# Attention values of two heads in one pass: unpadded V, both heads' probabilities as the moving operand, one PSUM bank per pair

### What does this kernel compute?

```python
p = rmsnorm(x, g_mix[l]) @ w_in[l]                 # q, k, v of A, B, C and three gates
o_b = neighborhood_attention(q_b, k_b, v_b, rpb)   # softmax(q k^T + bias) @ v, 8 heads of 64
o_c = dilated_attention(q_c, k_c, v_c, t5_c)       # the same form, 8 heads of 64
merged = g0 * (o_a @ w_br_a) + g1 * (o_b @ w_br_b) + g2 * (o_c @ w_br_c)
x = x + merged @ w_o
```

### What does the change do?

For B and C the stationary operand becomes the V of both heads side by side (128 columns, no zeros), and the moving operand the probabilities of both heads (512 columns). Of the 128x512 product only two 64x256 blocks are used: head 0 in the upper partitions and left columns, head 1 in the lower and right. Each pair takes a whole bank, 6 or 7 in turn. ScalarE and VectorE take the outputs out in every round from 3 to 10, one 64x256 block at a time, instead of two pairs at a time in rounds 4, 6, 9 and 10. The values of pair `s` wait for the outputs of pair `s-2` to have left their bank. The outputs of B get a tile of their own (`b_parts`); `nat` moves into the second half of `gate`, and the final output into the tile of branch C's q and k; the zeroing on GpSimd goes.

```diff
-OT_AT = {4: [(BC, 0)], 6: [(BC, 1)], 9: [(BB, 0)], 10: [(BB, 1)], 14: [(BA, 0), (BA, 1)]}
+A_TURNS_AT = 14
-        nat = sb("nat", [P, 4, 512])
+        b_parts = sb("b_parts", [P, 2, BLK, S], F32R)
-        vh, vl = hTh, hTl
+        vh, vl = (part[:, 0, :].rearrange("p (t c) -> p t c", t=TILES) for part in (hTh, hTl))
+        nat = gate[:, 1, :, :].rearrange("p t (n c) -> p (t n) c", n=2)
+        def o_bank(s):
+            return bank[6 + s % 2][:, :].rearrange("p (m q) -> p m q", m=2)
+        def n_split(l, s):
+            return l * 10 + s + 1
...
 # ScalarE, round j
-                        act.activation(map_columns(vh[:, :, :]), v_of_pair(j - 1), ACT.Copy).then_inc(v_hi, 1)
+                        act.activation(vh, v_of_pair(j - 1), ACT.Copy).then_inc(v_hi, 1)
-                        dst, src = o_parts(b2, half)[0], o_turns(b2, half)
-                        act.activation(dst, src, ACT.Copy, ...).then_inc(o_hi, 1)
+                    if 3 <= j <= 10:
+                        act.wait_ge(pv_done, l * 12 + j - 2)
+                        for m in range(2):
+                            rows = slice(m * DH, (m + 1) * DH)
+                            act.activation(turned((j - 3) // 4)[0][rows, (j - 3) % 4, :], o_bank(j - 3)[rows, m, :], ACT.Copy).then_inc(o_hi, 1)
...
 # TensorE, values(s) of B and C
-                        if b == BB and blk % 2 == 0:
-                            pe.wait_ge(o_split, l * 6 + blk // 2 + 1)
-                        if s == 0:
-                            pe.wait_ge(zeros_set, l * 2 + 2)
-                        for m in range(2):
-                            for kb in range(TILES):
-                                w = slice(kb * P, (kb + 1) * P)
-                                last = three(o_turns(b, blk // 2)[:, blk % 2, :], vh[:, m, w], vl[:, m, w], pTh[:, m, kb, :],
-                                             pTl[:, m, kb, :], m == kb == 0, m == kb == 1)
+                        if s >= 2:
+                            pe.wait_ge(o_split, n_split(l, s - 2))
+                        for kb in range(TILES):
+                            last = three(o_bank(s), vh[:, kb, :], vl[:, kb, :], pTh[:, :, kb, :], pTl[:, :, kb, :], kb == 0, kb == 1)
...
 # VectorE, end of round j
+                    if 3 <= j <= 10:
+                        hi, lo = turned((j - 3) // 4)
+                        dve.wait_ge(o_hi, l * 18 + 2 * (j - 2))
+                        for m in range(2):
+                            rows = slice(m * DH, (m + 1) * DH)
+                            r = dve.tensor_tensor(lo[rows, (j - 3) % 4, :], o_bank(j - 3)[rows, m, :], hi[rows, (j - 3) % 4, :].bitcast(F32), ALU.subtract)
+                        r.then_inc(o_split, 1)
```

More of the change, by code:

```diff
@@ L85 @@
 PER_SLOT = [sum(slot_of(u) == s for u in range(UNITS)) for s in range(SLOTS)]
-def map_columns(ap, other=False):
-    return bass.AP(ap.tensor, ap.offset + (DH if other else 0), [list(ap.ap[0]), [S - DH if other else S + DH, 2], [P, TILES], [1, DH]])
 def bcast(ap, n):
@@ L129, in build @@
         gate = sb("gate", [P, 2, TILES, D])
+        nat = gate[:, 1, :, :].rearrange("p t (n c) -> p (t n) c", n=2)
+        y_tiles = qkT[:, BC, :, :, :].rearrange("p a b s -> p (a b s)").rearrange("p (q c) -> p q c", q=4)
         bias = sb("bias", [P, 2, 2, TILES, S])
@@ L197, in build @@
             sem, ("ff_diag_ready", "ff_row_product", "ff_row_ready", "ff_ones_set", "half_copied", "summed", "a_scaled"))
-        pool_pow, rstd_ready, a_rstd_ready, half_set, setup_done, lam_step, bias_masked, zeros_set, ones_set = map(
-            sem, ("pool_pow", "rstd_ready", "a_rstd_ready", "half_set", "setup_done", "lam_step", "bias_masked", "zeros_set", "ones_set"))
+        pool_pow, rstd_ready, a_rstd_ready, half_set, setup_done, lam_step, bias_masked, ones_set = map(
+            sem, ("pool_pow", "rstd_ready", "a_rstd_ready", "half_set", "setup_done", "lam_step", "bias_masked", "ones_set"))
         def n_unit(l, u, i=0):
@@ L243, in n_bias, with a_turns, a_parts, turned @@
             return 16 * DEPTH * BLK + l * (16 * sum(per[q // 4] for q in range(s % 2, PAIRS, 2))) + 16 * sum(per[q // 4] for q in range(s % 2, s + 1, 2))
[L245 to L252, removed]
+        def a_turns(half):
+            return bank[7 - half][:, :].rearrange("p (a b) -> p a b", a=2)
+        def a_parts(half):
+            w = slice(4 + 2 * half, 6 + 2 * half)
+            return xTh[:, w, :], xTl[:, w, :]
+        def o_bank(s):
+            return bank[6 + s % 2][:, :].rearrange("p (m q) -> p m q", m=2)
+        def turned(b):
+            return {BC: (oTh[:, :, :], oTl[:, :, :]), BB: (b_parts[:, 0, :, :], b_parts[:, 1, :, :]),
+                    BA: (xTh[:, 4:8, :], xTl[:, 4:8, :])}[b]
+        def n_split(l, s):
+            return l * 10 + s + 1
         def v_of_pair(s):
-            return v[:, s // 4, :, s % 4 * P:s % 4 * P + P].rearrange("p t (m d) -> p m t d", m=2)
+            return v[:, s // 4, :, s % 4 * P:s % 4 * P + P]
         def product_banks(j):
@@ L346, in _ @@
             sp.wait_ge(out0_ready, 1)
-            sp.dma_start(out[0, 0:P, :], nat[:, 0:2, :].rearrange("p a b -> p (a b)")).then_inc(out_stored, 16)
+            sp.dma_start(out[0, 0:P, :], y_tiles[:, 0:2, :].rearrange("p a b -> p (a b)")).then_inc(out_stored, 16)
             sp.wait_ge(out1_late, 1)
-            sp.dma_start(out[0, P:S, 512:D], nat[:, 3, :]).then_inc(out_stored, 16)
+            sp.dma_start(out[0, P:S, 512:D], y_tiles[:, 3, :]).then_inc(out_stored, 16)
             sp.wait_ge(out_stored, 48)
@@ L410, in _ @@
                 pool.memset(ones, 1.0).then_inc(ones_set, 1)
-                for part in (vh, vl):
-                    pool.memset(map_columns(part[:, :, :].bitcast(F32), other=True), 0.0).then_inc(zeros_set, 1)
                 pool.wait_ge(a_mean, l + 1)
@@ L626, in _ @@
                             e.then_inc(exp_done, 1)
-                    for b2, half in OT_AT.get(j, []):
-                        if b2 == BA:
-                            act.wait_ge(o_turned, l * 2 + half + 1)
[L630 to L633, removed]
-                        dst, src = o_parts(b2, half)[0], o_turns(b2, half)
-                        act.activation(dst, src, ACT.Copy, **({"scale": params[:, l, SUBLN:SUBLN + 1]} if b2 == BA else {})).then_inc(o_hi, 1)
+                    if 3 <= j <= 10:
[3 more added lines that the diff above has]
+                            act.activation(turned((j - 3) // 4)[0][rows, (j - 3) % 4, :], o_bank(j - 3)[rows, m, :], ACT.Copy).then_inc(o_hi, 1)
+                    if j == A_TURNS_AT:
+                        for half in range(2):
+                            act.wait_ge(o_turned, l * 2 + half + 1)
+                            act.activation(a_parts(half)[0], a_turns(half), ACT.Copy, scale=params[:, l, SUBLN:SUBLN + 1]).then_inc(o_hi, 1)
                     for w in due[1:]:
@@ L649, in _ @@
             act.wait_ge(tail_rstd, 1)
-            act.activation(nat[:, 0:2, :].rearrange("p a b -> p (a b)"), gate[:, 1, 0, :], ACT.Copy, scale=tail_scale[:, 0:1]).then_inc(out0_ready, 1)
+            act.activation(y_tiles[:, 0:2, :].rearrange("p a b -> p (a b)"), gate[:, 1, 0, :], ACT.Copy, scale=tail_scale[:, 0:1]).then_inc(out0_ready, 1)
             act.wait_ge(x_times_g, 3)
             act.wait_ge(tail_rstd, 2)
-            act.activation(nat[:, 2, :], gate[:, 1, 1, 0:512], ACT.Copy, scale=tail_scale[:, 1:2]).then_inc(out1_early, 1)
+            act.activation(y_tiles[:, 2, :], gate[:, 1, 1, 0:512], ACT.Copy, scale=tail_scale[:, 1:2]).then_inc(out1_early, 1)
             act.wait_ge(out1_early, 1)
-            act.dma_start(out[0, P:S, 0:512], nat[:, 2, :]).then_inc(out_stored, 16)
+            act.dma_start(out[0, P:S, 0:512], y_tiles[:, 2, :]).then_inc(out_stored, 16)
         @block.tensor
@@ L948, in values @@
                         if s == 4 * BA:
-                            pe.wait_ge(o_split, l * 6 + 2 * BB + 1)
+                            pe.wait_ge(o_split, n_split(l, 6))
                         else:
@@ L972, in turn_o @@
                     if half == 0:
-                        pe.wait_ge(o_split, l * 6 + 2 * BB + 2)
+                        pe.wait_ge(o_split, n_split(l, 7))
                     for k in range(2):
@@ L976, in turn_o @@
                         for t in range(TILES):
-                            last = pe.transpose(o_turns(BA, half)[:, k, t * P:(t + 1) * P], o[:, t, blk * P:(blk + 1) * P], ident[:, :])
+                            last = pe.transpose(a_turns(half)[:, k, t * P:(t + 1) * P], o[:, t, blk * P:(blk + 1) * P], ident[:, :])
                     last.then_inc(o_turned, 1)
@@ L995, in _ @@
                         if n == 0:
-                            pe.wait_ge(o_split, l * 6 + 2 * b + 2)
-                        th, tl, k0 = (xTh, xTl, 4) if b == BA else (oTh, oTl, 0)
+                            pe.wait_ge(o_split, n_split(l, 9 if b == BA else 4 * b + 3))
```

(18 more changed lines are left out.)

### What did one profiled run look like?

The page is one execution under the profiler, slowest core; times in us unless marked ns, Lnnn a source line. Parts: engine busy times, 40 slices in busy tenths (PEclk is TensorE's granted clock), DMA queues, the critical chain, the costliest instruction groups (busy, mean ns, idle before and its releaser), DMA issues.

```text
span 1293.3 us, 18344 instructions
## 1 busy us (share of the span) xinstructions
PE 1282.6 (99%) x7203; PEld 1102.6 (85%) x7203; DVE 852.5 (66%) x1187; ACT 666.0 (52%) x869; POOL 42.3 (3%) x56
## 2 busy tenths in 40 slices
PE   8999999999999999999999999999999999999997
PEld 6888889998888888888888888899988888888886
DVE  6766667545987866665676656655478887656665
ACT  5455445335866454455554454544367654544444
POOL 0411100000000000000000000000000000000000
PEclk9999999999999999999999999999999999999999
DMA  8778855564735445555555555455556345455551
GB/s 275 238 239 259 258 211 195 176 216 147 244 116 178 168 183 187 182 187 179 182 195 195 185 180 188 161 200 198 189 170 230 123 166 193 179 195 195 195 182 46
DMA packets 59358, 245.17 MB, mean 190 GB/s; under 512 B 21360, under 2 KB 27760, under 8 KB 32552
## 3 DMA queue, kind: packets, MB, share of 16 engines
q1 hardware_dynamic: 58160, 242.83, 54.5%
q10 hardware_dynamic: 1112, 1.57, 0.4%
q0 software_dynamic: 32, 0.02, 0.0%
HBM read 239.14 MB, written 5.27 MB: 189 GB/s over the span
## 4 chain that ended last, share of the span: by engine, by line
PE 97%; DVE 1%; ACT 1%; issue 1%; POOL 0%; POOLq 0%; DVEq 0%; ACTq 0%
PE bank L765 20%; PE bank L662 20%; PE bank L664 19%; PE bank L663 19%; PE bank L766 12%; PE bank L768 3%; PE bank L940 1%; PE bank L731 1%; PE bank L954 1%; PE bank L858 0%; PE bank L688 0%; PE bank L691 0%; PE bank L682 0%; ACT whi L436 0%; DVE h L1112 0%
## 5 line engine op out<-in xcount | busy, mean ns | idle before, releaser
L1053 DVE TENSOR_TENSOR wlo<-raw,whi 128x2048 fp32r<-128x2048 f32 x209 | 478.5, 2291 | 296.9 <-ACT whi L436 293.6
L436 ACT ACTIVATE whi<-raw 128x2048 fp32r<-128x2048 f32 x209 | 398.8, 1911 | 286.9 <-PE bank L664 176.4
L765 PE MATMUL bank<-xT,whi 128*128 128x512 f32 x1120 | 401.8, 398 | 0.0
L766 PE MATMUL bank<-xT,wlo 128*128 128x256 f32 x1280 | 333.1, 281 | 0.0
L766 PEld LDWEIGHTS bank<-xT,wlo 128*128 128x128 f32 x1280 | 241.4, 189 | 14.2
L765 PEld LDWEIGHTS bank<-xT,whi 128*128 128x128 f32 x1120 | 210.6, 188 | 46.3 <-DVE wlo L1053 0.9
L662 PE MATMUL bank<-whi,xT 128*128 128x512 f32 x432 | 171.8, 398 | 0.0
L664 PE MATMUL bank<-whi,xT 128*128 128x512 f32 x432 | 168.5, 390 | 0.0
L663 PE MATMUL bank<-wlo,xT 128*128 128x512 f32 x432 | 168.3, 390 | 0.0
L662 PE MATMUL bank<-whi,hTh 128*128 128x512 f32 x320 | 124.8, 390 | 0.0
L663 PE MATMUL bank<-wlo,hTh 128*128 128x512 f32 x320 | 124.5, 389 | 0.0
(11 more groups left out here) (166 smaller groups left out, 1488.7 us busy)
## 6 DMA issues: line engine op xcount, KB each, us to landing
raw<-in_stream SPq DMA_DIRECT2D x209, 1024.0 KB, 4.8
bias<-t_rows SPq DMA_DIRECT2D x24, 256.0 KB, 6.3
bias<-in_rpb SPq DMA_DIRECT2D x16, 256.0 KB, 7.8
masked<-bias SPq DMA_DIRECT2D x8, 512.0 KB, 6.9
bias<-masked SPq DMA_DIRECT2D x8, 512.0 KB, 4.6
raw<-in_stream SPq DMA_DIRECT2D x11, 256.0 KB, 7.1
x<-in_x SPq DMA_DIRECT2D x4, 256.0 KB, 5.2
gate<-in_g_final ACTq DMA_DIRECT2D x1, 512.0 KB, 3.8
```

The source lines that it names most:

```text
L436: act.activation(whi[:, s, :], raw[:, s, :], ACT.Copy).then_inc(hi_ready, 1)
L765: pe.matmul(bank[4 + blk][:, :], whi[:, s, w], both, start=a == 0 and k == 0, stop=False)
L766: last = pe.matmul(bank[4 + blk][:, 0:S], wlo[:, s, w], xT[:, 4 * a + k, 0, :], start=False, stop=False)
L1053: dve.tensor_tensor(wlo[:, s, :], raw[:, s, :], whi[:, s, :].bitcast(F32), ALU.subtract).then_inc(unit_split, 1)
```

### How fast was the old version?

| what | value |
|---|---|
| time, median of 3 (range) | 1295.13 us (1294.05 to 1295.53) |
| the profiled execution's time, its span | 1295.57 us, 1293.3 us |
| TensorE busy (PE), its weight loads (PEld) | 1282.6 us (99%), 1102.6 us (85%) |
| VectorE (DVE), ScalarE (ACT) | 852.5 us (66%), 666.0 us (52%) |
| chain that ended last: PE | 97% |
| round j=3 of layer 0, 331.43 to 340.31 us: PE, DVE, ACT busy | 8.88, 8.84, 6.46 us of 8.88 |
| round j=4, 340.31 to 349.19 us: PE, DVE, ACT busy | 8.88, 7.47, 6.73 us of 8.88 |
| round j=8, 375.83 to 384.71 us: PE, DVE, ACT busy | 8.88, 8.28, 5.68 us of 8.88 |
| granted TensorE clock in all of these rounds | 1.00 |

### What was predicted before the run?

The prediction took TensorE to bound the kernel where the change acts. From 1295.1 us it took off a gain of 2.1 and added stalls of 2.5, giving 1295.5 us, with a range of 1292.3 to 1298.8 us.

### Did it help?

New time over old: 1.0019, so close to no change.

The changed kernel takes 1298.09 us (median of 14 runs, 1296.44 to 1299.34), the kernel before 1295.24 us (14 runs). The ratio is 1.0019 with a 95% interval of 1.0011 to 1.0027: slower by about 2.5 us, 1.4 to 3.5 by the interval. The profiled execution has a span of 1296.0 us, against 1293.3 before.

A forecast was written before the change was run, and what follows sets the result against it.

The forecast's parts named there:

- the gain: TensorE, a pair's values: six matmuls of 512 columns replacing twelve of 256 save 0.08 to 0.19 us, 1.3 to 3.0 in all.
- what bounds the stage: Mixing stage: TensorE is the limit, with 97% of the span on its chain and rounds of 8.88 us.
- the bank comes free too late: VectorE's two subtractions after the scaling free the bank about 350.15 us; values would start at 350.09 or 0.1 earlier.
- the crowded rounds stall most: Mixing stage: rounds 3 and 8, with VectorE busy for 8.84 and 8.28 us, stall an estimated 0.3 to 0.5 us each.
- about every second round stalls: Mixing stage: values stall 0.1 to 0.2 us in about every second round, since a stalled TensorE gives VectorE time.
- the stalls in all: Mixing stage: waits for the bank cost 1 to 1.5 us a layer, 2 to 3 us in all, 2.5 in the sum.
- the small stalls: Mixing stage: values waiting for the bank lose 0.1 to 0.2 us in about every second round.
- the extra 0.1 us of a group's first matmul: A pair's values: six wide matmuls take about 1.46 us instead of 1.35 if the first's extra 0.11 stays.
- the centre: Whole kernel: the predicted time of 1295.5 us, within a range of 1292.3 to 1298.8 us.
- the 0.2% that had the best chance: Whole kernel: a time within 0.2% of the kernel before, given a chance of 0.58.
- The rival: Mixing stage: VectorE limits all eight rounds, each 0.3 us longer, ending near 1300 us; slower by over 0.2% had 0.24.

### Why was the prediction right about the wait and wrong about the gain?

The main cause of the measured loss is a wait that the change adds. With a whole bank per pair and two banks in turn, the values of a pair may start only when the outputs of the pair two before have been subtracted out of the bank, and that subtraction is the last thing in VectorE's round just ahead. With the outputs taken out one round earlier, by the same instructions at the same place in the round, the mixing stage of a layer (first scores to last) fell from 94.06 to 92.40 us, and the kernel took 1294.35 us, where the changed kernel takes 1298.09 and the kernel before 1295.2. So the late release costs 1.66 us a layer, 3.3 us in all. The wider matmuls give 0.3 us back, and 3.0 us are left; the times say 2.5 (1.4 to 3.5).

- **Right: what bounds the stage.** The prediction took TensorE to be the limit of the 8.88 us round. With the wait gone TensorE is busy for the whole of the 100 us that hold the stage in layer 0, and the rounds take 8.85 to 8.88 us.
- **Right: the bank comes free too late.** From the end of VectorE's scaling plus 0.75 us for two subtractions, the prediction had the bank free some 0.1 to 0.2 us after the values could start. Measured: the two ended 0.76 us after the scaling (341.23 against 340.47 us; their records, which begin a little before the scaling's end, last 0.85), and TensorE stood idle in front of the values of rounds 4, 6 and 9, and for 0.1 us in rounds 7 and 8. The Trainium skill, "TensorE: Matmul & The Clock Gate", section "Architectural detail: the array is 16× 32×32, not 1× 128×128", says that the queues of ScalarE and VectorE are strictly first in, first out, so a late release cannot pass the work ahead of it. The trace agrees: in each of these rounds the subtraction starts only as the scaling of the probabilities ends (339.33 + 1.14 = 340.47 us, and the subtraction's record begins at 340.38), although ScalarE's part of it was done by 338.5 us.
- **Right: the crowded rounds stall most. Half right: about every second round stalls.** The prediction expected a stall about every second round, since a stalled TensorE gives VectorE time, and 0.3 to 0.5 us after the two rounds in which VectorE is nearly full, rounds 3 and 8. Against the run with the earlier release, rounds 4 to 9 are longer by 0.48, 0.00, 0.19, 0.13, 0.09 and 0.78 us. The two large ones follow VectorE's rounds 3 and 8. After the first of them one round is free of a wait, as expected; then three in a row stall a little. VectorE starts its round 3 late: its bias begins at 333.40 us, behind a weight unit, where the scores had been done since about 332.0. Its round 8 begins with 1.28 us of products of the branch projection, and ends with the subtraction at 386.69 us, while the scores of round 9 began at 385.13 and the values wanted the bank 0.91 us later.
- **Undersized: the stalls in all.** The prediction put 2 to 3 us, 2.5 in its sum; they cost 3.3. The term that was short is round 9, with 0.78 us a layer where at most 0.5 was put; the small stalls, three of 0.09 to 0.19 us, are about what the prediction had for them. Its step also left something out: it let the values start as soon as the subtraction ends, and in all five rounds with a wait they started 0.14 to 0.16 us after that. Counted from the rows that is about 0.75 of the 1.66 us a layer; no run tried it by itself.
- **Wrong: the gain.** This is the step that failed. The prediction gave 0.08 to 0.19 us a pair, 1.3 to 3.0 us in all, for six matmuls of 512 columns in place of twelve of 256, and set 2.1 us into its sum. With the release early in both, six took a stage of 92.40 us and twelve 92.55: 0.15 us a layer, 0.3 in all. The 0.22 us that it took for one wide matmul came from the two starts 330.43 and 330.65 of rows rounded to 0.01 us; over a whole unit of the kernel before it is 0.228 (334.98 to 339.99 for 22 of them, first and last below), and for these six it is 0.236 after the first (332.30 to 333.48 for five, in the changed kernel). Two of the matmuls of 256 columns cost 0.24. With the same columns to move there was hardly anything to gain, and the extra 0.1 us of a group's first matmul, for which the prediction allowed, did stay: the first one costs 0.34 us.

```profile
334.98 0.39 PE L663 MATMUL bank<-wlo,xT 128*128 128x512 f32 x1
...
339.99 0.39 PE L664 MATMUL bank<-whi,xT 128*128 128x512 f32 x1
```

- **So the centre was too low.** A gain of 2.1 us and stalls of 2.5 made 1295.5 us; a gain of 0.3 and stalls of 3.3 make the measured 1298.1, near the upper end of the range of 1292.3 to 1298.8. Both errors ran the same way, 1.8 and 0.8 us; the width of the range held the time, by 0.7 us, and not the sum. Slower by 0.19% is also only just within the 0.2% that had the best chance, and the interval (1.0011 to 1.0027) reaches beyond it. Two figures do not follow from the prediction's own terms, and change nothing in the forecast: six matmuls at 0.22 us are 1.32 us and not 1.35, and without stalls its sum ends at 1293.0 us and not at 1292.5.
- **The rival falls.** The prediction's way to a slower kernel was that VectorE becomes the limit of all eight rounds, each 0.3 us longer, near 1300 us. Instead one of rounds 4 to 9 lost nothing and five lost 0.09 to 0.78 us. That VectorE's longer round as such holds TensorE up would have shown with the earlier release, where VectorE is busy for 82.16 us of the stage against 81.32 in the changed kernel, and TensorE lost nothing: the stage took 92.40 us. It would also have shown in the kernel before with the added subtractions alone, whose stage stayed at 92.55 us; that kernel took 1295.98 us, ratio 1.0007 (0.9998 to 1.0016).

Whether the earlier release is faster than the kernel before is not settled: 0.9995 (0.9986 to 1.0004).

### What carries over to other kernels?

When a buffer is reused sooner, ask where in its engine's round the release stands and how long before that the next user comes: here waits that made a round 0.1 to 0.8 us longer cost more than the whole change could give, and moving the same instructions one round ahead took the loss away. Merging matmuls without changing the columns that they move saved next to nothing here (start to start, 0.24 us for two of 256 and 0.236 for one of 512); measure such a cost over a whole group, not from two neighbouring rows. And look at the busiest round of the helping engine, not at its average: 66% busy over the span hid rounds of 8.84 in 8.88 us.

### What did the runs show of the hardware that was not expected?

- The six matmuls with two separate blocks of 256 probabilities as the moving operand cost 0.236 us each after the first, and those of the weight units in the same rounds 0.228 (334.58 to 339.59 us for 22 of them). Whether the two blocks are the reason was not tried.
- The first matmul of a pair's values costs 0.10 to 0.11 us more to the next start than its fellows, with 256 columns (0.23 against 0.12) as with 512 (0.34 against 0.236). After an idle wait it is less: from 341.38 to 341.68 us, 0.30.
- Half the partitions save VectorE nothing: a subtraction over 64x256 took 0.418 us and one over 128x256 0.416 (another operation over 128x256 that also reads a bank, `h`, took 0.419), so taking out two pairs by blocks costs four times 0.418 where one subtraction over 128x512 took 0.684. The Trainium skill, "Perfetto Trace Analysis", section "Optimizing Scalar/DVE Operations", says that each operation has a fixed overhead for reaching its data and that grouping into larger ones helps an engine that is saturated; the trace agrees, twice the columns costing 1.64 times as much (0.684 / 0.418).
- The brackets of the timeline show less idle time than there is: in layer 0 they add up to 1.38 us for a stage that lost 1.66, since the waits of 0.13 and 0.09 us in front of the values of rounds 7 and 8 carry none. TensorE's busy time over the stage, 92.46 of 94.06 us, shows 1.60, and the start of one round's scores to the next shows all.
- VectorE's subtraction and the matmul that waits for it do not follow at once: in all five rounds of each layer with a wait, 0.14 to 0.16 us lay between the end of the one's record and the start of the other's.
